# Moving the first stage's gate-row transfers from SyncE's queue to GpSimd's, and reordering VectorE's pieces around them

## The edit

The four groups of gate-row transfers leave SyncE's queue, where they stood between weight loads, and are issued by GpSimd after its sums of squares. In the list `after`, the low parts of blocks 0 and 1 ("LO", 0 and 1) move up to tile 4, the S5 table "T" 1 moves down to tile 7, R 1 to R 3 move down by some steps, and the S5 pieces "S", "Y", "y1" and "yo" move down by about a tile. The decay table of the S5 scan is now built in each round of "S" for that round alone, in a place of its own. GpSimd's splits of the wide weights stay as they are, behind the new transfers.

```diff
--- before.py
+++ after.py
@@ -139,7 +139,7 @@
 
         def new_stage(*carried):
             kept = {n: sems[n] for n in carried}
-            left = [s for n, s in sems.items() if n not in carried + ("h0_in", "bc_in", "toep_in", "pad_in")]
+            left = [s for n, s in sems.items() if n not in carried + ("h0_in", "bc_in", "toep_in", "pad_in", "gate_out", "cell_in")]
             sems.clear()
             sems.update(kept)
             stage[0] += 1
@@ -181,9 +181,9 @@
                 return self.reg[:, self.at - cols:self.at]
 
         KQ, VQ, LQ = (Carve(a.rearrange("p n t -> p (n t)")) for a in (dk, dv, lv))
-        BL_flat = KQ(2 * ST * 128)
-        BL = BL_flat.rearrange("p (m n) -> p m n", m=2 * ST)
-        decay = KQ(ST * CC5).rearrange("p (s c) -> p s c", s=ST)
+        BL = KQ(2 * ST * 128).rearrange("p (m n) -> p m n", m=2 * ST)
+        rq_flat = dk.rearrange("p n t -> p (n t)")[:, TA:TA + 4 * 3 * CC5]
+        decay = dk.rearrange("p n t -> p (n t)")[:, TA + 4 * 3 * CC5:TA + 5 * 3 * CC5].rearrange("p (s c) -> p s c", s=3)
         CL = VQ(2 * ST * LP * 16).rearrange("p (c s k o) -> p c s k o", c=2, s=ST, k=LP)
         X = VQ(2 * ST * (NY + 1)).rearrange("p (c s n) -> p c s n", c=2, s=ST)
         Ysb = VQ(16 * NY).rearrange("p (g n) -> p g n", g=16)
@@ -288,11 +288,11 @@
             return ps[3 + i % 3]
 
         after = {(2, 0): [("HI", 0)], (2, 1): [("u1", 0), ("u1", 1), ("HI", 1)], (2, 2): [("u1", 2), ("u1", 3), ("u1s", 0), ("HI", 2)],
-                 (3, 2): [("u1s", 1), ("u2", 0), ("u2", 1)], (4, 2): [("u2", 2), ("u2", 3)], (5, 2): [("u2s", 0), ("T", 1)],
-                 (6, 2): [("bt", k) for k in range(4)] + [("R", 0)], (7, 2): [("R", 1)], (8, 2): [("LO", 0)], (9, 2): [("LO", 1)],
-                 (10, 0): [("R", 2)], (14, 0): [("W0",)], (14, 2): [("kf", 0), ("kf", 1), ("LO", 2)], (15, 0): [("T", 2), ("XI",)],
-                 (16, 0): [("S", 0, 0), ("S", 0, 1)], (16, 2): [("S", 1, 0), ("S", 1, 1)], (17, 0): [("S", 2, 0), ("S", 2, 1)],
-                 (17, 2): [("Y", 0), ("Y", 1)] + [("y1", k) for k in range(4)], (18, 0): [("yo", 0)], (22, 0): [("GE", 0)],
+                 (3, 2): [("u1s", 1), ("u2", 0), ("u2", 1)], (4, 2): [("u2", 2), ("u2", 3), ("LO", 0), ("LO", 1)], (5, 2): [("u2s", 0)],
+                 (6, 2): [("bt", k) for k in range(4)] + [("R", 0)], (7, 0): [("T", 1)], (8, 2): [("R", 1)],
+                 (11, 0): [("R", 2)], (14, 0): [("W0",)], (14, 2): [("kf", 0), ("kf", 1), ("LO", 2)], (15, 0): [("T", 2), ("XI",)],
+                 (17, 0): [("S", 0, 0), ("S", 0, 1)], (17, 2): [("S", 1, 0), ("S", 1, 1)], (18, 0): [("S", 2, 0), ("S", 2, 1)],
+                 (18, 2): [("Y", 0), ("Y", 1)] + [("y1", k) for k in range(4)], (19, 0): [("yo", 0)], (22, 0): [("GE", 0)],
                  (23, 0): [("gl", 0), ("gl", 1)], (24, 0): [("GM", 0)], (26, 1): [("XT", 0)]}
 
         def then(n, b, *piece):
@@ -309,7 +309,7 @@
                     then(*at_, "LS", j)
                     then(*at_, "LD", j)
 
-        then(12, 2, "R", 3)
+        then(13, 0, "R", 3)
         then(15, 2, "R", 4)
 
         R_ACT = 9
@@ -501,29 +501,6 @@
                     if n >= 3:
                         sp_.wait_ge(sem("gemm"), turn(n - 3, 2) + 1)
                     sp_.dma_start(ring[n % 3], t["w_in"][n]).then_inc(sem(f"w{n % 3}"), 16)
-                    if n == 5:
-
-                        sp_.wait_ge(*evacuated(turn(2, NB - 1)))
-                        for k in range(4):
-                            sp_.dma_start(scr_g[k].rearrange("c g t -> g c t"), rows[32 * k:32 * k + H, 1, 0:SEQ].rearrange("g (c t) -> g c t", c=NC)).then_inc(sem("gate_out"), 16)
-                            sp_.dma_start(scr_gs[k], rows[32 * k:32 * k + H, 1, SEQ:T]).then_inc(sem("gate_out"), 16)
-                    if n == 6:
-                        sp_.wait_ge(sem("ext_ready"), 1)
-                        sp_.wait_ge(sem("gate_out"), 128)
-                        for k in range(4):
-                            sp_.dma_start(cell_raw[k][0:H * NC, :], scr_g[k].rearrange("c g t -> (c g) t")).then_inc(sem("cell_in"), 16)
-                            sp_.dma_start(cell_raw[k][64:NCELL, 0:DS], scr_gs[k]).then_inc(sem("cell_in"), 16)
-                    if n == 10:
-
-                        sp_.wait_ge(sem("r_dve"), 1)
-                        sp_.dma_start(scr_c[0].rearrange("c g k -> (c g) k"), cell_end[0:H * NC, :]).then_inc(sem("gate_out"), 16)
-                        sp_.wait_ge(sem("gate_out"), 144)
-                        sp_.dma_start(per_chunk[:, 0, :].rearrange("g (c k) -> g c k", c=NC), scr_c[0].rearrange("c g k -> g c k")).then_inc(sem("cell_in"), 16)
-                    if n == 12:
-                        sp_.wait_ge(sem("r_dve"), 2)
-                        sp_.dma_start(scr_c[1].rearrange("c g k -> g c k"), per_chunk[:, 1, :].rearrange("g (c k) -> g c k", c=NC)).then_inc(sem("gate_out"), 16)
-                        sp_.wait_ge(sem("gate_out"), 160)
-                        sp_.dma_start(carry[0:H * NC, :], scr_c[1].rearrange("c g k -> (c g) k")).then_inc(sem("cell_in"), 16)
                     if n == FIRST_SPLIT + 4:
                         sp_.wait_ge(sem("r_act"), R_ACT)
                         sp_.wait_ge(sem("r_dve"), 3)
@@ -585,6 +562,24 @@
                 pool.dma_start(craw, t["s5_c"]).then_inc(sem("bc_in"), 16)
                 for b in range(1, NB):
                     square_sum(pool, b)
+
+                pool.wait_ge(*evacuated(turn(2, NB - 1)))
+                for k in range(4):
+                    pool.dma_start(scr_g[k].rearrange("c g t -> g c t"), rows[32 * k:32 * k + H, 1, 0:SEQ].rearrange("g (c t) -> g c t", c=NC)).then_inc(sem("gate_out"), 16)
+                    pool.dma_start(scr_gs[k], rows[32 * k:32 * k + H, 1, SEQ:T]).then_inc(sem("gate_out"), 16)
+                pool.wait_ge(sem("ext_ready"), 1)
+                pool.wait_ge(sem("gate_out"), 128)
+                for k in range(4):
+                    pool.dma_start(cell_raw[k][0:H * NC, :], scr_g[k].rearrange("c g t -> (c g) t")).then_inc(sem("cell_in"), 16)
+                    pool.dma_start(cell_raw[k][64:NCELL, 0:DS], scr_gs[k]).then_inc(sem("cell_in"), 16)
+                pool.wait_ge(sem("r_dve"), 1)
+                pool.dma_start(scr_c[0].rearrange("c g k -> (c g) k"), cell_end[0:H * NC, :]).then_inc(sem("gate_out"), 16)
+                pool.wait_ge(sem("gate_out"), 144)
+                pool.dma_start(per_chunk[:, 0, :].rearrange("g (c k) -> g c k", c=NC), scr_c[0].rearrange("c g k -> g c k")).then_inc(sem("cell_in"), 16)
+                pool.wait_ge(sem("r_dve"), 2)
+                pool.dma_start(scr_c[1].rearrange("c g k -> g c k"), per_chunk[:, 1, :].rearrange("g (c k) -> g c k", c=NC)).then_inc(sem("gate_out"), 16)
+                pool.wait_ge(sem("gate_out"), 160)
+                pool.dma_start(carry[0:H * NC, :], scr_c[1].rearrange("c g k -> (c g) k")).then_inc(sem("cell_in"), 16)
 
                 pool.wait_ge(sem("toep_zero"), 1)
                 pool.wait_ge(*emptied(at("kf", 1)))
@@ -1103,16 +1098,13 @@
                     step(dve.memset(F[:, 0, :, 0:1], 1.0), wait=False)
                     step(dve.memset(F[:, 1, :, 0:1], 0.0))
                     grow(F, CC5, tq)
-                    step(dve.tensor_copy(decay, S(MAG8).unsqueeze(2).to_broadcast([P, ST, CC5])))
-                    step(dve.memset(decay[:, :, 0:1], 0.0))
-
                     dve.wait_ge(sem("h0_in"), 64)
                     l4 = [Lp[:, c, :, DS:DS + 1].to_broadcast([P, ST, DB]) for c in range(2)]
                     f8 = [x[:, 0:ST * DB].rearrange("p (s n) -> p s n", s=ST) for x in tq]
                     product(hend[:, 0, :, 1:1 + DB], hend[:, 1, :, 1:1 + DB], l4[0], l4[1], h0[:, 0], h0[:, 1], f8, 1)\
                         .then_inc(sem("hend_ready"), 1)
 
-                rq = [BL_flat[:, 512 * k:512 * (k + 1)] for k in range(4)]
+                rq = [rq_flat[:, 3 * CC5 * k:3 * CC5 * (k + 1)] for k in range(4)]
 
                 def XI_():
 
@@ -1128,6 +1120,8 @@
                     s0, s1 = ROUND[r]
                     n = s1 - s0
                     i = at("S", r, 1)
+                    step(dve.tensor_copy(decay[:, 0:n], sp[:, MAG8, s0:s1].unsqueeze(2).to_broadcast([P, n, CC5])))
+                    step(dve.memset(decay[:, 0:n, 0:1], 0.0))
                     dve.wait_ge(sem("fp"), i + 1)
                     xr, xi = (bank_of(i - 1 + k)[:, 0:n * NS].rearrange("p (s n) -> p s n", s=n) for k in range(2))
                     q = [x[:, 0:n * CC5].rearrange("p (s n) -> p s n", s=n) for x in rq]
@@ -1144,7 +1138,7 @@
                     dve.wait_ge(sem("dve_step"), step.n)
                     step(dve.tensor_tensor(gr, q[0], q[1], ALU.add), wait=False)
                     step(dve.tensor_tensor(gi, q[2], q[3], ALU.subtract))
-                    d = decay[:, s0:s1, :].rearrange("p s n -> p (s n)")
+                    d = decay[:, 0:n, :].rearrange("p s n -> p (s n)")
```

## What the kernel has to compute

```python
def decoder_layer(x, mem_k, mem_v, conv_buf, dn_s, ml_c, ml_n, ml_m, ssm_re, ssm_im, p):
    h = rmsnorm(x, p['norm_mix'])
    z = h @ p['w_in']
    (d_q, d_k, d_v, d_beta, d_alpha, d_gate,
     l_q, l_k, l_v, l_i, l_f, l_o, s_u) = jnp.split(z, _split_points(), axis=-1)
    qkv, new_conv = causal_conv_silu(jnp.concatenate([d_q, d_k, d_v], axis=-1), conv_buf, p['dn_conv_w'])
    ...
    beta = jax.nn.sigmoid(d_beta.astype(f32))
    g = -jnp.exp(p['dn_a_log'].astype(f32)) * jax.nn.softplus(d_alpha.astype(f32) + p['dn_dt_bias'].astype(f32))
    o, new_s = gated_delta_rule(q, k, v, g, beta, dn_s)
    ...
    hm, new_c, new_n, new_m = mlstm_chunkwise(...,
        l_i.astype(f32) + p['ml_i_bias'].astype(f32), l_f.astype(f32) + p['ml_f_bias'].astype(f32), ml_c, ml_n, ml_m)
    ...
    ys, new_re, new_im = s5_ssm(s_u, ssm_re, ssm_im, ...)
    ...
```

## Where the time went without the edit

| | before |
|---|---|
| time, median of 3 runs | 666.6 us (664.14 to 699.82) |
| the profiled execution | 669.05 us, span of its slowest core 667.3 us |
| spans of the 8 cores | 657.1 to 667.3 us |
| granted TensorE clock, by core | 0.907 to 0.926 of full speed |
| busy: TensorE / VectorE / ScalarE / GpSimd | 605.3 / 337.0 / 207.3 / 106.2 us |
| TensorE busy from 64 to 80 us | 13.98 of 16 us, granted clock 1.00 |
| TensorE busy from 80 to 101 us | 9.62 of 21 us, granted clock 0.76 |
| TensorE busy from 101 to 123 us | 15.84 of 22 us, granted clock 0.77 |
| TensorE busy from 123 to 195 us | 64.92 of 72 us, granted clock 0.72 to 0.93 |
| TensorE busy from 195 to 300 us | 104.34 of 105 us, granted clock 1.00 |

### Its profile

The page is one execution under the profiler, slowest core; times in us unless marked ns, Lnnn a source line. Parts: engine busy times, 40 slices in busy tenths (PEclk is TensorE's granted clock), DMA queues, the critical chain, the costliest instruction groups (busy, mean ns, idle before and its releaser), DMA issues.

```text
span 667.3 us, 15129 instructions; the slowest of 8 cores (657.1 to 667.3 us)
## 1 busy us (share of the span) xinstructions
PE 605.3 (91%) x6425; PEld 552.2 (83%) x6425; DVE 337.0 (51%) x727; ACT 207.3 (31%) x510; POOL 106.2 (16%) x113
## 2 busy tenths in 40 slices
PE   7899835987999999996989887899999999999996
PEld 5566835977989999996989787779984899999996
DVE  6787572799705675746867676644402211110001
ACT  4407742530042434235344532323211521110100
POOL 5720000542203423405113100000000000000000
PEclk9999987987789999996999898997888988889999
DMA  8611523411101421113110034008954497777820
GB/s 204 181 63 38 133 80 111 95 38 40 49 1 38 106 90 52 32 24 98 37 43 18 9 108 150 2 26 275 343 185 139 128 298 242 247 237 262 294 99 32
DMA packets 31281, 77.50 MB, mean 116 GB/s; under 512 B 6070, under 2 KB 14976, under 8 KB 31088
## 3 DMA queue, kind: packets, MB, share of 16 engines
q1 hardware_dynamic: 30416, 75.60, 36.7%
q0 software_dynamic: 800, 0.95, 0.8%
HBM read 73.68 MB, written 2.26 MB: 114 GB/s over the span
## 4 chain that ended last, share of the span: by engine, by line
PE 45%; DVE 4%; DMA 2%; ACT 2%; issue 1%; POOL 1%; DVEq 0%; SPq 0%; POOLq 0%
PE ps L2247 22%; PE ps L1619 8%; PE ps L2282 3%; PE ps L2310 2%; PE ps L1672 2%; DMA s_mem<-memT_in 1%; PE ps L2274 1%; DVE regA L1966 1%; PE ps L1721 1%; PE ps L1708 1%; PE ps L1666 1%; PE ps L1600 1%; PE ps L1695 1%; DVE regA L2005 1%; ACT regA L1855 0%
## 5 line engine op out<-in xcount | busy, mean ns | idle before, releaser
L643 PE MATMUL ps<-regA_ra,more_ra 128*128 128x344 f32 (+1 forms) x288 | 95.0, 330 | 2.9 <-POOL regW_ra L606 2.9
L644 PE MATMUL ps<-regH_ra,more_ra 128*128 128x344 f32 (+1 forms) x288 | 93.6, 325 | 0.0
L645 PE MATMUL ps<-regA_ra,regW_ra 128*128 128x344 f32 (+1 forms) x288 | 93.4, 324 | 0.0
L643 PEld LDWEIGHTS ps<-regA_ra,more_ra 128*128 128x128 f32 x288 | 55.6, 193 | 4.1 <-issue 3.7
L644 PEld LDWEIGHTS ps<-regH_ra,more_ra 128*128 128x128 f32 x288 | 55.4, 192 | 0.3
L645 PEld LDWEIGHTS ps<-regA_ra,regW_ra 128*128 128x128 f32 x288 | 55.4, 193 | 0.0
L2459 DVE TENSOR_TENSOR s_mem<-ps,s_mem 128x132 f32<-128x132 f32 x24 | 7.1, 295 | 80.2 <-PE ps L2247 76.1
L650 PE MATMUL ps<-regH,regW 128*128 128x135 f32 x192 | 29.6, 322 | 19.4 <-DMA regW<-w_in_in 19.4
L650 PEld LDWEIGHTS ps<-regH,regW 128*128 128x128 f32 x192 | 28.5, 231 | 20.1 <-DMA regW<-w_in_in 20.1
L1619 PE MATMUL ps<-regH,regA 64*64 64x64 f32 x960 | 33.6, 223 | 7.9 <-ACT regH L1884 4.8
L1619 PEld LDWEIGHTS ps<-regH,regA 64*64 64x64 f32 x960 | 31.1, 139 | 9.0 <-ACT regH L1884 5.1
(11 more groups left out here) (481 smaller groups left out, 1152.7 us busy)
## 6 DMA issues: line engine op xcount, KB each, us to landing
regA<-wst_in SPq DMA_DIRECT2D x40, 512.0 KB, 4.9
regH<-wst_in SPq DMA_DIRECT2D x40, 512.0 KB, 4.8
regW<-w_in_in SPq DMA_DIRECT2D x27, 512.0 KB, 4.3
feat<-wst_in SPq DMA_DIRECT2D x8, 384.0 KB, 6.3
s_mem<-scr SPq DMA_DIRECT2D x20, 96.0 KB, 3.4
s_mem<-scr_h SPq DMA_DIRECT2D x17, 96.0 KB, 3.0
regA<-xT_in SPq DMA_DIRECT2D x2, 688.0 KB, 10.2
regA<-xT_in SPq DMA_DIRECT2D x1, 1376.0 KB, 17.5
```

The costliest lines, as they stand in the source:

```text
L643: pe.matmul(bank[:, 0:bw(b)], hi, in_hi[:, k, blk(b)], start=(k == 0), stop=False)
L644: pe.matmul(bank[:, 0:bw(b)], hi, in_lo[:, k, blk(b)], start=False, stop=False)
L645: ins = pe.matmul(bank[:, 0:bw(b)], lo, in_hi[:, k, blk(b)], start=False, stop=(k == KT - 1))
```

## A guess before measuring

TensorE was taken to set the pace: 16 us of weight waits, 2.9 of first splits and about 3 of S5 tables sum to 22, less 2 for late loads; 666.6 - 20 gives 647 us, 8 in 10 between 637 and 660.

## Timing with the edit

Run time went up by 1.7%.

| | before | after |
|---|---|---|
| time, median of 4 runs | 667.09 us | 676.43 us |
| ratio after / before | | 1.0169, 95% interval 1.0113 to 1.0225 |
| the profiled execution | 669.05 us | 671.85 us |
| its spans, mean of the 8 cores | 662.1 us | 664.6 us |

The kernel became slower by 1.7%, where 3% faster was forecast. The cores of one die at times show a lower granted clock than the others, and the ratio and its interval leave such executions out.

A forecast was written before the change was run, and what follows sets the result against it.

The forecast's parts named there:

- The weight waits would nearly close: Narrow tiles of the first stage: TensorE's three stretches of waiting for weights, 19.4 us, nearly close; 16 us kept.
- The 19.4 us: First stage, narrow tiles: TensorE's standstill for weights behind SyncE's gate-row transfers, three stretches, 11.4 us the longest.
- The four small gate transfers would take about 11 us: Gate chain on GpSimd's queue: a copy landed in 2.3 us, so four transfers cost about 11 us instead of some 20.
- The wide tiles would begin near 107 us: First stage, after the carry and the split of the first wide weight: wide tiles begin near 107 us instead of 123.
- GpSimd's first split would be done in time, 2.9 us: Start of the wide tiles: Toeplitz row copies and first splits done before they are needed, saving 2.9 us.
- The S5 pieces one tile later would save about 3 us: Wide tiles: S5 pieces ask for VectorE's tables one tile later, saving about 3 of 3.6 us.
- TensorE sets what follows, so the gain reaches the end: After the first stage: TensorE sets the pace, so the 20 us gain reaches the kernel's end, 647 us.
- VectorE beside GpSimd: Way to slower: each of GpSimd's twenty issues costs VectorE 2.1 us, ScalarE blocks, 42 against 22 us, near 687; slower 0.06.
- The row of 2.30 us: VectorE's work beside GpSimd's: 2.30 us where its neighbours took 0.17, the basis for the way to slower.

## Looking back

### Why the prediction was wrong

The main cause: the prediction followed TensorE and the queues, and VectorE was the engine that set the first stage behind its narrow tiles. VectorE finished the long S5 table (a chain of small products that the S rounds of the first wide tiles need, "T" 2 in the list) at 150.0 us before and at 150.1 us after (medians of 8 cores), while TensorE came to the wide tiles earlier. What the freed weight queue gave was turned into new waits for VectorE, and the reordering lengthened VectorE's own chain. With the table moved in front of the gate steps that VectorE idles for (it started at 91.4 us instead of 126.8), the carry step put behind the first split and the S5 pieces put back, the last wide matmul started 13.5 us earlier than in the kernel before, and spans of cores at a mean granted clock of 0.93 or more were 12.2 us shorter. With those two moves and the table left in its place the last wide matmul started at 296.3 us, where it had been before (296.2), and the spans were 4.1 us shorter. The loss against the kernel before goes with the reordering: by itself it made spans at like clock (0.89 to 0.93) 10.4 us longer, and the queue move by itself left them as they were (-0.2 us).

Point by point:

- **The weight waits would nearly close.** Right: they fell from 13.7 to 5.3 us in the median of the cores. The 19.4 us that the prediction started from was the worst of the 8 cores, the one that the page shows; the seven others had 11.9 to 14.8 us. The base of the sum was too large by some 6 us.
- **The four small gate transfers would take about 11 us.** Wrong: they took 3.6, 9.3, 5.4 and 6.2 us to land, 24.5 us on the slowest core, 17.7 to 25.0 on the eight. The whole chain, from the ends of the cells to the carry, took 27.1 us where SyncE's queue had taken 21.0 (medians), so this step lost 6 us and did not save 9. The estimate took 2.3 us from copies that moved rows on the chip at a quiet time. These went through memory, the slowest beside weight loads of 512 KB that took 9.9 us. The Trainium skill, "DMA: Bandwidth & Descriptors", section "Issuing engines are not separate DMA queues", says that DMAs run on the same 16 engines and interleave, whichever engine started them. The trace agrees as far as it goes: 0.4 KB on GpSimd's queue took 9.3 us to land beside weight loads on SyncE's that took 9.9. No run here shows the same transfer with the weight loads held back.
- **The wide tiles would begin near 107 us.** They began at 118.4 us, though the narrow part ended at 105.8. VectorE's queue had the carry step ahead of the first split, and that step waited 12.2 us for its transfer. With the step moved behind the split alone, the wide tiles began at 110.6 us.
- **GpSimd's first split would be done in time, 2.9 us.** The wait did go, but by luck: VectorE kept the wide tiles back until 118.4 us. With the carry step behind the split alone the wide tiles began at 110.6 us, and TensorE waited 2.8 us for GpSimd again.
- **The S5 pieces one tile later would save about 3 us.** Wrong in sign. The prediction counted how far TensorE's asking moved and not what now stood ahead of it on VectorE: a full convolution, 128x1031, 5.0 us, came between the second and third round, and each round copied its part of the decay table (0.55 us for three columns of states). The wait for the S rounds fell by 1.1 us and a wait of 7.4 us for Y appeared. With only the order changed and the queue left alone, this wait (7.1 us) was there, and the stage ended 6.3 us later than before.
- **TensorE sets what follows, so the gain reaches the end.** Wrong, and this is the step that the forecast stood on. The stretch from the first to the last wide matmul grew from 175.8 to 182.0 us. The waits inside it (S rounds, Y, GpSimd's first split) grew on core 4 from 3.6 + 2.9 = 6.5 us to 2.2 + 7.1 = 9.3 us. The rest went with the granted clock: from 183 to 195 us, behind the wait for Y, it was 0.50 (1.2 GHz) where it had been 0.72, and from 195 to 207 us 0.72 where it had been 1.00. One run speaks for the wait as the cause of this: in the changed kernel with the S5 pieces back in their old places the wait for Y was gone, and the stretch from 183 to 195 us had 0.98 on core 0.
- **VectorE beside GpSimd.** The prediction named this as its way to slower, through the issuing of the copies. That didn't happen: GpSimd issued the first eight in 0.52 to 0.62 us each. The row of 2.30 us that it went by was no witness for it: the product began at 135.24 us, when the sixteen copies had all been issued (by 133.2) and GpSimd had begun a split of a weight at 135.15. The splits do stretch VectorE's work: the table took 14.0 us when GpSimd was not splitting weights, and 20.5 to 26.3 us (medians of 8 cores) when it was; a product of 128x32 that took 0.19 us in the one place took 1.89 us in the other, from 131.66 us, beside a split from 131.57. The Trainium skill, "SBUF — State Buffer", section "Who interferes with whom", says that a VectorE instruction with two SBUF inputs contends with a GpSimd instruction that reads SBUF. The stretched products have two such inputs and the splits read a weight there, so the rows agree. The table was longer by 9.3 us before (0.8 of it the decay table, which it then still built) and by 7.7 us after than it was in a quiet place.

How much of the measured 9 us is explained: the last wide matmul starts 3.7 us later, and spans of cores at a mean granted clock from 0.89 to 0.93 are 4.0 us longer (666.1, mean of 28, against 662.1, mean of 8). The profiled executions differ by 2.8 us. What makes the medians of the timed runs differ by 9 us and not by 4 was not settled. Behind the first stage the spans vary with the granted clock, in the kernel before too, and whether the change has a part in that is open. Open too is how the loss of the reordering divides among its moves and the decay table by rounds.

### What to carry to other kernels

When a wait is taken from the busiest engine, read which engine it meets next: list for the others when their long pieces end, and ask whether those ends move. Here an engine that was busy for half of the span held the stage, most of all by one piece, 14 us long in a quiet place, that stood late. A wait of the slowest core is not the wait of the kernel, so take a term from all cores before it enters a sum. And when pieces are moved down a shared order, write down what now stands in front of each of them on its own engine's queue.

### What the runs showed of the hardware that was not expected

- A transfer of 0.4 KB through memory took 9.3 us to land on a queue of its own, beside weight loads that took 9.9 us (6.2 to 10.0 us on the eight cores; 10.0 on the core whose weight loads took 10.0 in the median); another of the same size on the same queue took 3.6 us.
- A chain of small VectorE products, the S5 table, took 14.0 us alone, the same on all 8 cores, and 20.5 to 26.3 us (medians of 8 cores) beside GpSimd's splits.
- In five profiles two cores showed a granted clock of 0.81 from 210 to 240 us, while the two other cores of their die, as busy as they, showed 1.00.
- On two chips the same kernel had cores with mean granted clocks of 0.95, 0.90 and 0.87 in one and the same set of runs, with spans near 640, 666 and 679 us. A change of 4 us can't be seen in medians there, and can be seen in the start times of one stage.
